# Squares added on GpSimd before the LayerNorm sum, and a weight split moved behind the last residual

## Chip, cores and metric

One core of one Trainium2 chip runs the whole program. The metric is the device time of one execution in microseconds (us), smaller is better. Times are a median of several executions; the rows come from one more execution, taken by the hardware profiler. All data are 32-bit floats.

## What is computed

One step of a two-layer decoder trunk. 288 tokens go through it side by side: 256 tokens of a prompt and 8 x 4 tokens of a sample group. Layer 0 mixes tokens with HGRN2, layer 1 with GLA, and each is followed by a squared-ReLU MLP. What matters here is the LayerNorm, of which there are four:

```
x <- LayerNorm(ALPHA * x + (1 + gate) * sublayer(h))

mu  = mean(x, -1)
xc  = x - mu
var = mean(xc * xc, -1)
out = xc * rsqrt(var + EPS) * w + b        # over D_MODEL = 2048 features
h   = out * (1 + scale) + shift            # input of the next sub-layer
```

The four norms stand behind the HGRN2 output projection (norm 0), the MLP of layer 0 (norm 1), the GLA output projection (norm 2) and the MLP of layer 1 (norm 3, whose result is the output y).

## The kernel before

**Layout.** The residual stream `z` lies in SBUF as 128 partitions x 16 blocks x 288 tokens: feature block kb on the partitions, tokens along the free axis. A mean over features is thus a sum over 16 blocks and over 128 partitions. TensorE does both: a product with a matrix of ones (`ones`) that accumulates in PSUM.

**The large products.** Every weight matrix is streamed once in tiles of 512 KB. SyncE's queue loads a tile into one of 8 slots of a ring (`raw`), waiting, in its own fixed order, until the tile that lay there has been used (line 510). ScalarE rounds the tile to `w_hi` (`cast`, line 1322), VectorE subtracts it from the tile to get the rest `w_lo` (`split`, line 1959), and TensorE computes three products of it (lines 601 to 603: hi x hi, hi x lo, lo x hi). Both run AHEAD = 3 tiles ahead of TensorE. In a step s of a stage of 32 or 64 steps, VectorE issues first `split` of tile s + 3, then the rest of the step's work; for the last three steps this is a tile of the next stage. Some slots of the ring hold tiles of the adaLN projection `in_w_ada` ("ada", "lead" tiles); TensorE multiplies them directly (`ada`, line 613) and uses eight of them as filler behind a norm.

**A norm, early part.** While the last product of a stage still runs, the norm is prepared (`early_norm`, line 2370, VectorE). GpSimd has summed the first 12 blocks of z (`feature_sum`, line 2804), TensorE has turned that into a provisional mean `mu` (line 983), and VectorE subtracts it from z in four chunks of four blocks (`center`, line 2374, 128x1152 each): chunk 0, then 1, 2 and 3 in the last three steps. Behind chunk 3 it forms `mlp_ds`, the sum of blocks 12 and 13 (line 2400). ScalarE squares each chunk into the buffer `mlp_sq` as it is centered (line 1673; of chunk 3 at first only blocks 12 and 13). In the last step of norms 0, 1 and 2 VectorE then issues one more `split`; norm 3 has none left to issue.

**A norm, last panel.** The last step of the product (`apart=True`) finishes block 14 first and block 15 1.6 us later. `last_panel` (line 2364, VectorE) adds each into z when it is finished (`residual_block`, lines 2347, 2349, 2356) and adds it into `mlp_ds` (line 2358). ScalarE squares blocks 14 and 15 (line 1673, 128x288).

**A norm, TensorE's part** (`layer_norm`, lines 985 to 1006), in this order on its queue:
- line 992: fifteen products with 32 columns of ones, one for each block of squares 0 to 14, spread over four column groups of the array, into PSUM bank 5;
- line 996: ones x `mlp_ds`, the correction of the mean, into bank 7;
- line 998: ones x the square of block 15, into bank 4;
- line 1000: ones x the partial sums of line 992, which ScalarE has copied out of bank 5 (line 1703), into bank 4 too;
- line 613 (norms 0 to 2): the first eight ada tiles as filler; in norm 3 idle products (line 1006).

VectorE takes the correction of the mean from bank 7 (line 2479), squares it (2481), computes the variance with bank 4 (2483), and begins to shift z (2471). ScalarE computes the reciprocal root, VectorE scales z (2475), ScalarE and VectorE build the next input `a_hi`, `a_lo` (1348, 1352, 1971, 1972, 2505), and TensorE's next product starts with the first `a_lo` (line 601). GpSimd applies the affine part to z (line 2815) beside that.

Semaphores that order this: `ln_centered` (chunks and blocks centered), `ln_squared` (squares done; six in each norm), `ln_parts`, `ln_dsum` (mlp_ds complete), `ln_delta`, `ln_var`. Each engine's instructions are issued in the order of its own program.

Of the kernel before, what the change touches and what calls it, by code (L numbers as in the profile page):

```python
# [22 lines left out]
ALU = mybir.AluOpType  # L23
# [7 lines left out]
T = TP + TS  # L31
# [12 lines left out]
AHEAD = 3  # L44
# [139 lines left out]
HGO = Stage(HG, 1, 32, {0: 4, 1: 4, 2: 6, 3: 2, 11: 4, 13: 4, 15: 4, 17: 4}, emptied_by="V" * 8)  # L184
MLP0 = Stage(HGO, 4, 64, {s: 8 for s in range(0, 48, 12)}, "A" * 8 + "V" * 8, lead=KB, opening=MLP_OPENING)
# [62 lines left out]
def build_program(nc, A):  # L248
# [80 lines left out]
    def S(name):  # L329
        if name not in sems:  # L330
            sems[name] = nc.alloc_semaphore(name)
        return sems[name]
# [24 lines left out]
    ln_parts, ln_parts_out = S("ln_parts"), S("ln_parts_out")  # L357
    half_done, ln_dsum, ln_delta, ln_spread = S("half_done"), S("ln_dsum"), S("ln_delta"), S("ln_spread")
    ln_squared, ln_var, ln_rstd, ln_scaled = S("ln_squared"), S("ln_var"), S("ln_rstd"), S("ln_scaled")
    y_turned, y_stored = S("y_turned"), S("y_stored")  # L360
    y_read = {"A": S("y_read_act"), "V": S("y_read_dve")}
    y_last = S("y_last")
# [218 lines left out]
    def _(pe):  # L581
# [403 lines left out]
        def layer_norm(i, filler=None):  # L985

            for c in range(4):
                pe.wait_ge(ln_squared, 6 * i + (c + 1 if c < 3 else 5))  # L990
                for j in range(4 if c < 3 else 3):
                    last = mm(b5[32 * j:32 * j + 32, 0:T], ones[:, 0:32], mlp_b["sq"][:, 4 * c + j, :], start=c == 0,  # L992
                              stop=c == (3 if j < 3 else 2), skip_group_check=True, tile_position=(0, 32 * j))
            last.then_inc(ln_parts, 1)
            pe.wait_ge(ln_dsum, i + 1)
            mm(b7[:, 0:T], ones[:, :], mlp_b["ds"][:, :], start=True, stop=True).then_inc(ln_delta, 1)
            pe.wait_ge(ln_squared, 6 * i + 6)
            mm(b4[:, 0:T], ones[:, :], mlp_b["sq"][:, KB - 1, :], start=True, stop=False)
            pe.wait_ge(ln_parts_out, i + 1)
            mm(b4[:, 0:T], ones[:, :], rstd[:, :], start=False, stop=True).then_inc(ln_var, 1)  # L1000
            if filler:
                filler(0, RING)
            else:

                for _ in range(16):
                    mm(b6[:, 0:P], ones[:, :], ones[:, :], start=True, stop=True)
# [942 lines left out]
    def _(dve):  # L1949
# [452 lines left out]
        def out_projection(st, tail, e, layer):  # L2402
            for s in range(32):
                if s == 1:
                    low_part(e, 2, o_buf[:, 8:12, :])
                for x in ((2 * s, 2 * s + 1) if s < 5 else (10,) if s == 5 else ()):
                    tail(x)
                if s >= 29:
                    early_norm(2, 5, s)
                split(st, 0, s + AHEAD)  # L2410
                if s == 5:
                    for x in range(11, 18):
                        tail(x)
                if s == 5:
                    low_part(e, 3, o_buf[:, 12:16, :])
                if s and s - 1 in GLO_DONE:
                    p = GLO_DONE.index(s - 1)
                    dve.wait_ge(tile_done, st.tile(0, s - 1) + 1)
                    if p == 0:
                        if layer:  # L2420
                            dve.wait_ge(z_ready, 2)
                    residual(st, 0, p, layer, 2, p, (b6, b7) if p == 2 else None)
                if s < 29:
                    early_norm(2, 5, s)
            last_panel(st, 0, 7, layer, 2, 2)

        def hg_out_projection():
            pn = HG_PAIRS - 1
            hg_read(pn, 6, True)
            level_mul(H, hg, pn, 8)  # L2430
            silu_mul(H, 2 * pn + 2, hg["g"][:, :, :], panel(HG, 3), HG, pn, 3)
            hg_read(pn, 7, True)
            low_part(1, 1, o_buf[:, 4:8, :])
            split(HGO, 0, 3)
            hg_read(pn, 8, True)
            hg_key_mul(pn)
            low_part(1, 2, o_buf[:, 8:12, :])
            split(HGO, 0, 4)
            hg_spread(pn)
            hg_sample_split(pn)  # L2440
            split(HGO, 0, 5)
            split(HGO, 0, 6)
            hg_scale(pn, 0)
            split(HGO, 0, 7)
            hg_scale(pn, 1)
            low_part(1, 3, o_buf[:, 12:16, :])
            split(HGO, 0, 8)
            hg_masked(pn)
            mod_update(0, 88, 1, ADA_HGO, [b7[:, 0:256]])
            for s in range(6, 32):  # L2450
                if s >= 29:
                    early_norm(0, 2, s)
                split(HGO, 0, s + AHEAD)
                if s == 22:
                    mod_update(1, 0, 1, ADA_HGO2, [b7[:, 0:256]])
                if s and s - 1 in OUT_DONE:
                    p = OUT_DONE.index(s - 1)
                    dve.wait_ge(tile_done, HGO.tile(0, s - 1) + 1)
                    residual(HGO, 0, p, 0, 2, p)
                if 7 <= s <= 10:  # L2460
                    hg_state(pn, s - 7, (b4, b5, b7, b4)[s - 7])
                if s < 29:
                    early_norm(0, 2, s)
            last_panel(HGO, 0, 7, 0, 2, 0)

        hg_out_projection()

# [73 lines left out]
        def mlp(st, e, n, layer, with_ada, last_n=False):  # L2541
            opening = isinstance(n, int) and n == 0
            for s in range(4 if opening else 0, 64):
                if last_n and s >= 61:
                    early_norm(*((1, 3) if st is MLP0 else (3, None)), s - 32)
                if not (last_n and st is MLP1 and s + AHEAD >= 64):
                    split(st, n, s + AHEAD)
                if opening and s == 6:
                    mod_update(1, *((8, 1, ADA_LN0) if with_ada else (88, 1, ADA_LN2)), [b7])
                if s % 4 == 0 and (8 if opening else 4) <= s <= 32 or opening and s == 7:  # L2550
                    p = s // 4 - 1
                    r = mlp_b["r"][:, p % 2]
                    dve.wait_ge(act_high, act_base[e] + 8 * n + p + 1)
                    step(V.tensor_tensor(r, r, r, ALU.mult))
                    V.tensor_tensor(act_lo[:, 2 * p:2 * p + 2, :], r, act_hi[:, 2 * p:2 * p + 2, :].bitcast(F32),
                                    ALU.subtract).then_inc(act_ready, 1)
                if s % 4 == 0 and s > 32:
                    if s == 36:
                        dve.wait_ge(z_ready, 1 if st is MLP0 else 3)
                    dve.wait_ge(tile_done, st.tile(n, s - 1) + 1)  # L2560
                    residual(st, n, s // 4 - 1, layer, 5, s // 4 - 9)
                if with_ada and s == 54:
                    mod_update(1, 16 * n + 16, 2, ADA_MLP0 + n, [b6[:, 0:256], b6[:, 256:512]])
                if last_n and 32 <= s < 61:
                    early_norm(*((1, 3) if st is MLP0 else (3, None)), s - 32)
            if last_n:
                last_panel(st, n, 15, layer, 5, 1 if st is MLP0 else 3)
            else:
                dve.wait_ge(tile_done, st.tile(n, 63) + 1)
                residual(st, n, 15, layer, 5, 7)  # L2570
# [203 lines left out]
    def _(pool):  # L2774
# [21 lines left out]
        def feature_sum(i, before):  # L2796
# [9 lines left out]
                        step(add)  # L2806
            add.then_inc(ln_sum, 1)

        def affine(i):

            for n, (first, last_kb) in enumerate(PIECES):
                pool.wait_ge(a_float, 4 + 5 * i + n + 1)
                pool.wait_ge(a_sample, 4 + 5 * i + n + 1)
                for kb in range(first, last_kb):
                    last = nc.gpsimd.tensor_scalar(z[:, kb, :], z[:, kb, :], awb[:, 0, kb:kb + 1], awb[:, 1, kb:kb + 1],  # L2815
                                                   ALU.mult, ALU.add)
            last.then_inc(z_ready, 1)
# [2 lines left out]
            sums(H, hg, n, 0)  # L2820
        pool_steps += 8 * HG_PAIRS
        feature_sum(0, z_before[HGO])
        affine(0)
        feature_sum(1, z_before[MLP0] + 8 * (MLP0.iters - 1))
        affine(1)
        before_gla = pool_steps
        with pool.Fori(0, GLA_HEADS) as n:
            sums(G, gl, n, before_gla)
        pool_steps += 8 * GLA_HEADS
        feature_sum(2, z_before[GLO])  # L2830
        affine(2)
        feature_sum(3, z_before[MLP1] + 8 * (MLP1.iters - 1))

    block.__exit__(None, None, None)

# [68 lines left out]
```

## Time and profile before

| What | Value |
|---|---|
| Median of 3 runs | 3082.52 us (3081.77 to 3083.75) |
| The profiled execution | 3080.98 us, its span 3079.2 us |
| TensorE (PE) busy | 3015.8 us, 98% of the span |
| VectorE (DVE) busy | 1739.8 us, 57% |
| ScalarE (ACT) busy | 1310.7 us, 43% |
| GpSimd (POOL) busy | 298.3 us, 10% |
| Granted TensorE clock, mean | 0.992 of full speed |
| Read from HBM | 650.88 MB |

The span is the time from the first to the last instruction; the 1.8 us around it belong to the execution's own time. In the rows, PE is TensorE's matrix product, PEld its weight load, SPq the issuing of transfers on SyncE's queue. L992 is line 992 of the kernel. A row of the timeline has the start in us from the begin of the span, the duration in us, the engine, the line and operation, output <- inputs, shape, the number of instructions merged into it (x), and in brackets the idle time of the engine ahead of it and what ended that.

### The profile page before, as it was taken

Reading aid. Unit: us, or ns where it says so; the run is one execution under the profiler, and the core shown is the slowest. Engines: PE = TensorE matmul, PEld = TensorE weight load, DVE = VectorE, ACT = ScalarE, POOL = GpSimd, SP = SyncE. Lnnn points to the kernel's source line nnn. Section 1 sums busy time; section 2 is a strip of 40 time slices with the busy share of each in tenths; the row PEclk is TensorE's granted clock in tenths of the full one; section 3 lists DMA queues with packets and bytes.
Section 4 is the critical chain, followed back from the end, with each engine's and each line's share of the span. In section 5 each row is a group of like instructions: output and inputs, shape, how many; then the busy total and the mean of one; then the engine's idle time right before and its main releaser. Section 6 shows DMA issues by size and latency. Waiting matters only on the chain. (4 is left out here: it accounts for less than half of the span.)

```text
span 3079.2 us, 65585 instructions
## 1 busy us (share of the span) xinstructions
PE 3015.8 (98%) x26652; PEld 2834.4 (92%) x26652; DVE 1739.8 (57%) x2479; ACT 1310.7 (43%) x1723; POOL 298.3 (10%) x290
## 2 busy tenths in 40 slices
PE   7899999999999999999999999999999999999999
PEld 3689999989899999999999899998999999999998
DVE  2577766765744444444446767766664454454445
ACT  1455555553533343333333544544353343343434
POOL 0112111111300000000001402210130000000000
PEclk8999999999999999999999999999999999999999
DMA  9888888888786686776775875675575555555552
GB/s 375 279 268 262 257 269 272 272 293 265 265 282 211 212 258 211 241 242 202 259 250 169 269 239 187 188 239 197 160 250 165 164 166 166 167 167 165 165 165 79
DMA packets 541632, 685.57 MB, mean 223 GB/s; under 512 B 22225, under 2 KB 469257, under 8 KB 541065
## 3 DMA queue, kind: packets, MB, share of 16 engines
q1 hardware_dynamic: 485602, 627.59, 63.1%
q10 hardware_dynamic: 55760, 54.04, 5.4%
q8 instruction: 210, 3.44, 0.5%
q14 instruction: 60, 0.49, 0.0%
HBM read 650.88 MB, written 30.67 MB: 221 GB/s over the span
## 5 line engine op out<-in xcount | busy, mean ns | idle before, releaser
L1959 DVE TENSOR_TENSOR w_lo<-raw,w_hi 128x1024 fp32r<-128x1024 f32 x804 | 990.8, 1236 | 1148.3 <-ACT w_hi L1322 1145.0
L1322 ACT ACTIVATE w_hi<-raw 128x1024 fp32r<-128x1024 f32 x804 | 849.2, 1059 | 1487.6 <-PE main L603 1187.2
L601 PE MATMUL main<-a_hi,w_hi 128*128 128x288 f32 x4224 | 1273.6, 302 | 8.2 <-DVE a_lo L2505 7.3
L603 PE MATMUL main<-a_hi,w_lo 128*128 128x288 f32 x4224 | 1247.9, 295 | 0.0
L602 PE MATMUL main<-a_lo,w_hi 128*128 128x288 f32 x4224 | 1247.5, 295 | 0.0
L601 PEld LDWEIGHTS main<-a_hi,w_hi 128*128 128x128 f32 x4224 | 795.3, 188 | 43.2 <-issue 26.8
L602 PEld LDWEIGHTS main<-a_lo,w_hi 128*128 128x128 f32 x4224 | 795.7, 188 | 4.5 <-issue 1.9
L603 PEld LDWEIGHTS main<-a_hi,w_lo 128*128 128x128 f32 x4224 | 795.4, 188 | 0.0
L603 PE MATMUL main<-act_hi,w_lo 128*128 128x288 f32 x2048 | 604.8, 295 | 0.0
L602 PE MATMUL main<-act_lo,w_hi 128*128 128x288 f32 x2048 | 604.6, 295 | 0.0
L601 PE MATMUL main<-act_hi,w_hi 128*128 128x288 f32 x2048 | 603.7, 295 | 0.0
L601 PEld LDWEIGHTS main<-act_hi,w_hi 128*128 128x128 f32 x2048 | 384.8, 188 | 1.8 <-issue 1.6
L603 PEld LDWEIGHTS main<-act_hi,w_lo 128*128 128x128 f32 x2048 | 384.6, 188 | 0.0
L602 PEld LDWEIGHTS main<-act_lo,w_hi 128*128 128x128 f32 x2048 | 384.5, 188 | 0.1
L613 PE MATMUL bank<-raw,c_t 128*32 128x256 f32 x3072 | 200.5, 395 | 20.2 <-DMA raw<-in_w_ada 18.5
L613 PEld LDWEIGHTS bank<-raw,c_t 128*32 128x32 f32 x3072 | 88.3, 111 | 101.2 <-DMA raw<-in_w_ada 42.6
L2804 POOL TENSOR_TENSOR mu<-z 128x288 f32<-128x288 f32 x4 | 4.3, 1067 | 1606.5 <-DVE z L2339 1606.5
L2784 POOL TENSOR_TENSOR hg_suf<-hg_suf,hg_pre 128x256 f32<-128x256 f32 (+1 forms) x64 | 55.6, 869 | 548.7 <-ACT hg_x L1436 548.7
L2815 POOL TENSOR_SCALAR z<-z,awb 128x288 f32<-128x288 f32 x48 | 78.5, 1650 | 87.1 <-ACT ln_h L1348 87.1
L2325 DVE SCALAR_TENSOR_TENSOR z<-main,mod,z 128x256 f32<-128x256 f32 x150 | 65.2, 476 | 5.1 <-PE main L603 5.1
L2784 POOL TENSOR_TENSOR gl_suf<-gl_suf,gl_pre 128x256 f32<-128x256 f32 (+1 forms) x32 | 38.6, 1207 | 294.8 <-ACT gl_x L1436 294.8
L2804 POOL TENSOR_TENSOR mu<-mu,z 128x288 f32<-128x288 f32 x40 | 46.1, 1153 | 193.1 <-DVE z L2339 191.5
(331 smaller groups left out, 2028.7 us busy)
## 6 DMA issues: line engine op xcount, KB each, us to landing
raw<-in_w_ada SPq DMA_DIRECT2D x384, 512.0 KB, 4.8
raw<-in_w_up SPq DMA_DIRECT2D x256, 512.0 KB, 4.7
raw<-in_w_down SPq DMA_DIRECT2D x256, 512.0 KB, 3.6
raw<-in_hg_w_in SPq DMA_DIRECT2D x128, 512.0 KB, 6.5
raw<-in_gla_w_in SPq DMA_DIRECT2D x100, 512.0 KB, 4.4
raw<-in_hg_w_out SPq DMA_DIRECT2D x32, 512.0 KB, 7.9
gl_s<-in_state_gla ACTq DMA_DIRECT2D x32, 512.0 KB, 5.6
out_new_gla_sample<-gl_s ACTq DMA_DIRECT2D x32, 512.0 KB, 4.5
```

The costliest lines, as they stand in the source:

```text
L601: mm(out, hi, x_hi[:, kb, :], start=kb == 0, stop=False)
L602: mm(out, hi, x_lo[:, kb, :], start=False, stop=False)
L603: last = mm(out, lo, x_hi[:, kb, :], start=False, stop=kb == KB - 1)
L613: last = mm(bank[32 * j:32 * j + 32, col:col + 256], c_t[:, NSEQ * kb:NSEQ * kb + 32], raw[:, slot, j * 256:(j + 1) * 256], start=first, s ...
L1322: F(w_hi[:, st.split_slot(g)].rearrange("p k n -> p (k n)"), raw[:, slot, :], ACT.Copy).then_inc(hi_ready, 1)
L1959: V.tensor_tensor(w_lo[:, s].rearrange("p k n -> p (k n)"), raw[:, slot, :], w_hi[:, s].rearrange("p k n -> p (k n)").bitcast(F32), ALU.su ...
L2325: V.scalar_tensor_tensor(out=z[:, kb, 0:TP], in0=one[:, 0:TP], scalar=mod[:, layer, gate * KB + kb, 0:1], in1=z[:, kb, 0:TP], op0=ALU.mult ...
L2784: nc.gpsimd.tensor_tensor(suf1, suf1, last_of(pre2), ALU.add).then_inc(pool_step, 1)
L2804: add = nc.gpsimd.tensor_tensor(mu[:, :], first, z[:, kb, :], ALU.add)
L2815: last = nc.gpsimd.tensor_scalar(z[:, kb, :], z[:, kb, :], awb[:, 0, kb:kb + 1], awb[:, 1, kb:kb + 1], ALU.mult, ALU.add)
```

## The change

For each norm, GpSimd adds the squares of chunk 1 and then of chunk 2 onto those of chunk 0, in place, in two instructions of 128x1152. TensorE first sums blocks 12, 13 and 14 (three products), then waits for GpSimd's second addition (`ln_added`) and sums the four blocks that hold the sums (four products). In norms 0, 1 and 2, the split that VectorE issued in the last step ahead of the last panel is issued behind the last panel.

```diff
-            for c in range(4):
-                pe.wait_ge(ln_squared, 6 * i + (c + 1 if c < 3 else 5))
-                for j in range(4 if c < 3 else 3):
-                    last = mm(b5[32 * j:32 * j + 32, 0:T], ones[:, 0:32], mlp_b["sq"][:, 4 * c + j, :], start=c == 0,
-                              stop=c == (3 if j < 3 else 2), skip_group_check=True, tile_position=(0, 32 * j))
+            pe.wait_ge(ln_squared, 6 * i + 5)
+            for j in range(3):
+                mm(b5[32 * j:32 * j + 32, 0:T], ones[:, 0:32], mlp_b["sq"][:, 12 + j, :], start=True, stop=False,
+                   skip_group_check=True, tile_position=(0, 32 * j))
+            pe.wait_ge(ln_added, 2 * i + 2)
+            for j in range(4):
+                last = mm(b5[32 * j:32 * j + 32, 0:T], ones[:, 0:32], mlp_b["sq"][:, j, :], start=j == 3, stop=True,
+                          skip_group_check=True, tile_position=(0, 32 * j))
             last.then_inc(ln_parts, 1)
...
+        def add_squares(i):
+
+            for c in (1, 2):
+                pool.wait_ge(ln_squared, 6 * i + c + 1)
+                nc.gpsimd.tensor_tensor(mlp_b["sq"][:, 0:4, :], mlp_b["sq"][:, 0:4, :], mlp_b["sq"][:, 4 * c:4 * c + 4, :], ALU.add
+                                        ).then_inc(ln_added, 1)
+                pool.wait_ge(ln_added, 2 * i + c)
...
         feature_sum(0, z_before[HGO])
+        add_squares(0)
         affine(0)
```

`add_squares(i)` stands in the same way behind `feature_sum(i, ...)` of the other three norms. The split, shown for the HGRN2 output projection (the GLA projection and the MLP of layer 0 have the same edit):

```diff
-                split(HGO, 0, s + AHEAD)
+                if s < 31:
+                    split(HGO, 0, s + AHEAD)
...
             last_panel(HGO, 0, 7, 0, 2, 0)
+            split(HGO, 0, 31 + AHEAD)
```

## Rows read from the trace of the kernel before

**Rows 1.** Timeline of norm 0, TensorE
```profile
791.67 2.14 PE L992 MATMUL bank<-mlp_sq,ones 128*32 128x288 f32 x30
793.74 0.75 PE L996 MATMUL bank<-mlp_ds,ones 128*128 128x288 f32 x2
...
795.39 3.66 PE L613 MATMUL bank<-raw,c_t 128*32 128x256 f32 x64
...
800.81 0.40 PE L601 MATMUL main<-a_hi,w_hi 128*128 128x288 f32 x1 [1.76 <-DVE a_lo L2505]
```

**Rows 2.** Timeline of norm 0, VectorE
```profile
787.68 1.35 DVE L2374 TENSOR_TENSOR z<-z,mu 128x1152 f32<-128x1152 f32 x1
789.14 0.46 DVE L2400 TENSOR_TENSOR mlp_ds<-z 128x288 f32<-128x288 f32 x1
789.80 1.23 DVE L1959 TENSOR_TENSOR w_lo<-raw,w_hi 128x1024 fp32r<-128x1024 f32 x1 [0.20 <-ACT w_hi L1322]
...
791.78 0.46 DVE L2358 TENSOR_TENSOR mlp_ds<-mlp_ds,z 128x288 f32<-128x288 f32 x1
...
793.11 0.46 DVE L2358 TENSOR_TENSOR mlp_ds<-mlp_ds,z 128x288 f32<-128x288 f32 x1
794.53 0.46 DVE L2479 TENSOR_SCALAR mu<-bank 128x288 f32<-128x288 f32 x1 [0.96 <-PE bank L996]
```

**Rows 3.** Timeline of norm 0, ScalarE: squares of chunks 1 and 2
```profile
786.42 2.21 ACT L1673 ACTIVATE mlp_sq<-z 128x1152 f32<-128x1152 f32 x2
```

**Rows 4.** Timeline of norm 3, VectorE and TensorE
```profile
3047.00 3.90 DVE L2374 TENSOR_TENSOR z<-z,mu 128x1152 f32<-128x1152 f32 x3
...
3055.25 0.20 DVE L2356 TENSOR_TENSOR z<-z,zs 128x32 f32<-128x32 f32 x1
...
3057.07 0.46 DVE L2358 TENSOR_TENSOR mlp_ds<-mlp_ds,z 128x288 f32<-128x288 f32 x1
...
3058.13 0.75 PE L996 MATMUL bank<-mlp_ds,ones 128*128 128x288 f32 x2
```

**Rows 5.** Timeline, GpSimd's additions beside VectorE's splits
```profile
757.43 0.81 POOL L2804 TENSOR_TENSOR mu<-mu,z 128x288 f32<-128x288 f32 x1
757.47 1.85 DVE L1959 TENSOR_TENSOR w_lo<-raw,w_hi 128x1024 fp32r<-128x1024 f32 x1 [1.07 <-ACT w_hi L1322]
...
770.39 1.71 POOL L2804 TENSOR_TENSOR mu<-mu,z 128x288 f32<-128x288 f32 x1
```

**Rows 6.** Timeline behind norm 0: one GpSimd operation and VectorE beside it
```profile
807.01 3.92 POOL L2815 TENSOR_SCALAR z<-z,awb 128x288 f32<-128x288 f32 x1
...
809.29 1.34 DVE L2475 TENSOR_TENSOR z<-z,rstd 128x1152 f32<-128x1152 f32 x1
```

**Rows 7.** Timeline in the HGRN2 stage: GpSimd addition, VectorE reading PSUM
```profile
643.33 0.73 POOL L2784 TENSOR_TENSOR hg_suf<-hg_suf,hg_pre 128x256 f32<-128x256 f32 x1 [3.01 <-ACT hg_x L1436]
...
643.65 0.31 DVE L2132 COPY_PREDICATED hg_near<-masks,bank 128x128 f32<-128x128 uint8 x1
```

**Rows 8.** Timeline of SyncE's queue around norm 0
```profile
785.14 6.25 SPq L510 DMA_DIRECT2D raw<-in_w_ada  x3
796.09 0.38 SPq L510 DMA_DIRECT2D raw<-in_w_up  x1
```

**Rows 9.** The page, part 6: transfers, KB each, median us to landing
```profile
raw<-in_w_ada SPq DMA_DIRECT2D x384, 512.0 KB, 4.8
```

**Rows 10.** A stretch with a gap: busy us of PE, PEld, DVE, ACT, POOL; PEclk
```profile
694.75:698.16 3.41, 1.75 (x10) 1.30 (x9) 2.33 (x2) 3.22 (x4) 0.00 (x0) 0.88 0.48 159
```

**Rows 11.** Timeline of TensorE behind that gap
```profile
697.60 0.44 PE L602 MATMUL main<-a_lo,w_hi 128*128 128x288 f32 x1
697.84 0.44 PE L603 MATMUL main<-a_hi,w_lo 128*128 128x288 f32 x1
...
701.01 0.29 PE L602 MATMUL main<-a_lo,w_hi 128*128 128x288 f32 x1
701.14 0.29 PE L603 MATMUL main<-a_hi,w_lo 128*128 128x288 f32 x1
```

More of the change, by code:

```diff
@@ L359, in build_program @@
     ln_squared, ln_var, ln_rstd, ln_scaled = S("ln_squared"), S("ln_var"), S("ln_rstd"), S("ln_scaled")
+    ln_added = S("ln_added")
     y_turned, y_stored = S("y_turned"), S("y_stored")
@@ L2409, in out_projection @@
                     early_norm(2, 5, s)
-                split(st, 0, s + AHEAD)
+                if s < 31:
+                    split(st, 0, s + AHEAD)
                 if s == 5:
@@ L2425, in out_projection @@
             last_panel(st, 0, 7, layer, 2, 2)
+            split(st, 0, 31 + AHEAD)
         def hg_out_projection():
@@ L2452, in hg_out_projection @@
                     early_norm(0, 2, s)
-                split(HGO, 0, s + AHEAD)
+                if s < 31:
+                    split(HGO, 0, s + AHEAD)
                 if s == 22:
@@ L2545, in mlp @@
                     early_norm(*((1, 3) if st is MLP0 else (3, None)), s - 32)
-                if not (last_n and st is MLP1 and s + AHEAD >= 64):
+                if not (last_n and (st is MLP1 and s + AHEAD >= 64 or s == 63)):
                     split(st, n, s + AHEAD)
@@ L2567, in mlp @@
                 last_panel(st, n, 15, layer, 5, 1 if st is MLP0 else 3)
+                if st is MLP0:
+                    split(st, n, 63 + AHEAD)
             else:
@@ L2822, in _ @@
         feature_sum(0, z_before[HGO])
+        add_squares(0)
         affine(0)
         feature_sum(1, z_before[MLP0] + 8 * (MLP0.iters - 1))
+        add_squares(1)
         affine(1)
@@ L2830, in _ @@
         feature_sum(2, z_before[GLO])
+        add_squares(2)
         affine(2)
         feature_sum(3, z_before[MLP1] + 8 * (MLP1.iters - 1))
+        add_squares(3)
     block.__exit__(None, None, None)
```

## The prediction, made before the changed kernel ran

> **What bounds the kernel now.** The busy shares of the page come first: TensorE is busy in nearly all of the span, so elsewhere than in the norms the change must add or take TensorE's idle time to count, and it touches nothing there. Then the timeline of one norm, engine by engine. On TensorE the fifteen products of squares are 30 records that start at 791.67 and are followed by line 996 at 793.74 [rows 1]: 2.07 us, 0.069 for a record. The reader is to see that all of this is on the path: nothing else is left for TensorE, and its next large product waits for `a_lo`, at the end of the chain from line 996. On VectorE, `mlp_ds` is complete at 793.11 + 0.46 = 793.57 [rows 2], only 0.17 us before line 996 starts. So two chains end there side by side, and a shorter sum alone gains little. VectorE's is late because a split of 1.23 us stands ahead of the first residual. In norm 3, without that split, the second L2358 starts at 3057.07 and line 996 at 3058.13 [rows 4]. Norms 1 and 2 have the same rows as norm 0, 894.54 and 1433.94 us later; norm 3 is alone.
>
> Last I looked at what GpSimd and VectorE do to each other, since GpSimd is idle in the norms now and gets work there. An addition of 128x288 lasts 0.81 us undisturbed, and 1.71 when it is issued during a split [rows 5]. And the split that is issued 0.04 us behind such an addition lasts 1.85 us in place of 1.23 [rows 2, 5]: it is held for 0.62, and goes on 0.14 us before GpSimd's recorded end. A third row shows who gets in: a GpSimd operation issued at 807.01 ends at 810.93, 0.30 us behind the last of several VectorE operations in close succession, which ends at 810.63 [rows 6]. So an addition with SBUF operands and a VectorE operation with two SBUF inputs exclude each other for their whole length, and a gap of about 0.1 us on VectorE is enough for GpSimd to begin.
>
> **The change, part by part.**
>
> *Fewer products.* Fifteen products become seven: 16 records less, 1.10 us, in each norm. Three of the seven can run as soon as block 14 is squared.
>
> *The split moved.* In norm 0 the second L2358 starts 1.44 us behind line 992's start (793.11 - 791.67); in norm 3, where line 996 starts 2.07 behind line 992 too, line 992 starts at 3056.06 and the second L2358 1.01 behind it. So the move frees 0.43 us there. Then line 996 would start at 793.14 + 0.05, 0.55 us earlier, and in norm 3 also 0.55 earlier (3057.07 + 0.46 + 0.05 against 3058.13): the dsum caps the gain, not the 1.10. But the split now lies between the last L2358 and L2479. It can begin at about 793.05 and frees VectorE 1.14 later, at 794.2, against L2479 at 794.53 now: the gain left in norms 0 to 2 is 0.3 us each. Best case of the whole change: 3 x 0.3 + 0.55 = 1.5 us gained.
>
> The moved split also releases a slot of the ring. SyncE issues three ada loads up to 791.4, the last when this split has ended at 791.03, and the next at 796.09 [rows 8]. That last load carries the eighth tile of the filler. It will be issued some 3 us later in the best case and 6.5 in the forecast below, and lands 4.8 us behind [rows 9]. The filler takes 3.66 us for its eight tiles, and TensorE then waits until 800.81 [rows 1], which moves with the norm, to 803.8. Issued at 797.6, the tile lands at 802.4 and its eighth of the filler ends at 802.9: 0.9 us of cover is left, so I price it at nothing. Should it land 1.7 us later still, it would cost 0.8.
>
> *The two additions.* No row shows one of 128x1152. From below: 0.81 us, if size were free. From above: four times that, 3.24. Two rows differ in size, 0.73 for 256 elements and 0.81 for 288 [rows 5, 7]: 0.0025 us an element, 0.81 + 864 x 0.0025 = 3.0. As 0.01 us of rounding moves this by 0.27, I take 2.8, near the upper end. The Trainium skill (GPSIMD Engine Reference, Elementwise, side-by-side cycle accounting) gives 4497 ns for 2048 elements, so an estimate of 2.5 for 1152; the sum by it would be 2.2 us smaller over the four norms.
>
> The squares of chunks 1 and 2 are done at about 787.55 and 788.63 [rows 3]. At 787.6 VectorE is in a split, with chunk 3's subtraction close behind, until 789.03. Its next operation, L2400, comes at 789.14 [rows 2]: in that gap the first addition begins. VectorE gets back in 2.8 - 0.28 = 2.5 us later (0.14 less at either end, as in rows 5), at 791.5. L2400 runs to 792.0. The second addition begins there and holds until 794.5. Queued on VectorE behind L2400 are the two residual blocks. Their first operations (L2347, L2349) read PSUM and one SBUF tensor and pass, L2356 (z and zs, both SBUF) is held to 794.5. The first L2358 then starts at 794.7 against 791.78, 2.9 late, the second 1.33 later as now, line 996 at 796.5 against 793.74: 2.8 late. The moved split adds 0.2 in front of L2479. Who waits: ScalarE for its two squares, TensorE for `mlp_ds`, then the whole chain. **Each of norms 0 to 2: 3.0 us longer.** TensorE's own wait for `ln_added` (794.6) ends earlier than this and costs nothing beyond it.
>
> Norm 3: chunks 1 to 3 are centered without a break until 3050.90 [rows 4]. Additions 3050.9 to 3053.4, L2400 to 3053.9, then to 3056.4. L2356, issued at 3055.25, is held 1.1 us; the second L2358 starts at 3057.9 against 3057.07, line 996 at 3058.4 against 3058.13: **0.3 us longer**.
>
> That VectorE operations with a PSUM input pass: one of 128x128 lasts 0.31 us in the midst of an addition [rows 7]. The Trainium skill (SBUF, State Buffer, Who interferes with whom) has the rule that a DVE instruction with at most one SBUF input does not contend; by that rule, the trace agrees. If L2347 were held as well, each norm would take 0.6 us more, 2.4 in all.
>
> *The clock.* Now TensorE hardly rests in a norm. Afterwards it is idle from 791.7 to 795, then works for less than 2 us up to the filler. In one stretch of this kind, TensorE was busy 1.75 of 3.41 us [rows 10], and behind it the products are 0.24 us apart, at the lower of the two levels (1.2 against 2.4 GHz), and 0.13 apart from 701 on [rows 11]: 14 products, 1.5 us. Between nothing and 1.5 for each of norms 0 to 2; part of it would fall into the filler, which has cover. I take 0.5 each: 1.5 us.
>
> **Sum:** 3 x 3.0 + 0.3 + 1.5 = 10.8 us. The profiled execution, 3080.98, would become 3091.8; the median of the runs shown stands 1.54 above it, so 3082.52 + 10.8 = 3093.3.
>
> **Rivals.**
>
> *A, the forecast:* 0.68. Its own range: an addition of 3.24 us adds 0.88 to each norm, 3.5 in all, one of 2.4 takes 3.2 away, the clock adds 3 or takes 1.5: 3089 to 3098.
>
> *B, one-way:* VectorE is not held, only GpSimd, and TensorE waits for `ln_added` in place of the sum. For it: rows 6 and the 1.71 show GpSimd held for long; a hold of VectorE is shown only up to 0.62. Against it: exactly that 1.85. Additions 789.03 to 794.4, four products (8 x 0.069), line 996 at 795.05: 1.3 us late in three norms; in norm 3 they end at 3056.3, in time, and 0.55 is gained. 3 x 1.3 - 0.55 = 3.4: 3085.9. Chance 0.10.
>
> *C, the other side, not slower:* the additions are done beside the rest. Place: between the end of chunk 3's subtraction and the second L2358. It decides by the length of an addition: up to about 1.1 us, both holds fit into VectorE's waits for the two halves of the product, and at 1.4 the gain is used up; above that `mlp_ds` gets late. The best case above, 1.5 us gained: 3081.0. For it speaks only that the price of size is not shown. Chance 0.14.
>
> *D, more of everything:* long additions, and the lower clock at the start of each following product, and the eighth ada tile late: 9.3 + 3.5 + 4.5 + 0.8, up to 3101. Chance 0.08.
>
> That the change does not do what it says is little: the seven products and their waits stand in the diff; 14 records must be seen in place of 30.
>
> **Numbers.** 0.2% is 6.2 us, about what a measurement of this kernel can tell from no change. The likeliest case gives 3093.3. The range reaches from B to the upper end of A, 3084 to 3098; it leaves out C and most of D. Slower by over 0.2%: nearly all of A, and D, 0.73. Within: B, C and a rest of A with additions of 2.3 us and a clock that holds, 0.26. Faster by over 0.2%: no case gives it, 0.01.
>
> **What would show it.** Line 992 with 56 records in place of 120. In norms 0 to 2, GpSimd additions of 2.7 to 2.9 us, with the first recorded from 787.6 to about 791.7 because it waits; L2400 of some 2.8 us in place of 0.46, L2356 of about 2 us in place of 0.19; line 996 2.8 us later behind the last large product. In norm 3, line 996 0.3 later. Behind the norms, some products 0.24 apart. Wrong would be: L2400 and L2356 at their old length with TensorE idle before the four products (B), or line 996 at 0.5 us behind the dsum's old place (C).

## The result, and the profile after

The changed kernel takes 3099.29 us, the median of 6 runs (3094.53 to 3100.52), against 3081.81 for the kernel before, also 6 runs (3080.72 to 3083.75): ratio 1.0057, 95% interval [1.0046, 1.0067]. It is 17.5 us slower; the forecast was 10.8 us slower with an upper end of 3098. The direction was right, and so was the main mechanism: additions on GpSimd hold VectorE. The size was not, and the result lies 1.3 us above the range. The profiled execution took 3100.51 us, its span is 3098.7 us, and the lines are some higher than before (L2374 is now L2378, L2400 L2404, L2356 L2360, L2358 L2362, L996 L1000, L2479 L2487, L601 L602).

Part 1 of the page after, and the one new group of its part 5 (busy us, mean ns; idle before it):

```profile
PE 3021.0 (97%) x26588; PEld 2835.2 (91%) x26588; DVE 1757.5 (57%) x2479; ACT 1310.9 (42%) x1723; POOL 317.5 (10%) x298
...
L2823 POOL TENSOR_TENSOR mlp_sq<-mlp_sq 128x1152 f32<-128x1152 f32 x8 | 25.5, 3185 | 60.1 <-ACT mlp_sq L1677 59.8
```

TensorE has 64 records less and yet 5.2 us more of busy time (3015.8 before): something made its work slower. The other 14.3 us of the 19.5 by which the span grew are idle time. VectorE's busy time grew by 17.7 us with the same 2479 instructions: held instructions count as busy.

The timeline of norm 0 after, VectorE and GpSimd, answers to [rows 2]:

```profile
787.36 6.38 POOL L2823 TENSOR_TENSOR mlp_sq<-mlp_sq 128x1152 f32<-128x1152 f32 x2 [15.55 <-ACT mlp_sq L1677]
787.40 3.87 DVE L2378 TENSOR_TENSOR z<-z,mu 128x1152 f32<-128x1152 f32 x1
791.37 2.69 DVE L2404 TENSOR_TENSOR mlp_ds<-z 128x288 f32<-128x288 f32 x1
...
794.71 0.19 DVE L2360 TENSOR_TENSOR z<-z,zs 128x32 f32<-128x32 f32 x1
794.94 0.46 DVE L2362 TENSOR_TENSOR mlp_ds<-mlp_ds,z 128x288 f32<-128x288 f32 x1
```

Two instructions of VectorE are held: chunk 3's subtraction, 3.87 us in place of 1.35, and `mlp_ds`, 2.69 in place of 0.46. The first addition is issued 0.04 us ahead of the subtraction and gets in; the second, already waiting, gets into the 0.10 us between the subtraction's end (791.27) and L2404. L2360 is not held.

TensorE in the same norm, against [rows 1]:

```profile
795.43 0.70 PE L992 MATMUL bank<-mlp_sq,ones 128*32 128x288 f32 x3 [3.98 <-ACT mlp_sq L1677]
...
797.51 1.33 PE L1000 MATMUL bank<-mlp_ds,ones 128*128 128x288 f32 x2
798.63 1.17 PE L1002 MATMUL bank<-mlp_sq,ones 128*128 128x288 f32 x2
799.59 1.17 PE L1004 MATMUL bank<-rstd,ones 128*128 128x288 f32 x2
800.68 3.66 PE L614 MATMUL bank<-raw,c_t 128*32 128x256 f32 x64
...
806.10 0.40 PE L602 MATMUL main<-a_hi,w_hi 128*128 128x288 f32 x1 [1.76 <-DVE a_lo L2513]
```

Seven products of squares take 2.08 us (795.43 to 797.51), as long as fifteen did before (2.07). The product behind them takes 1.33 us in place of 0.75. So all of it ran at about half speed. The same in a table by stretches (length; busy us and records of PE, PEld, DVE, ACT, POOL; granted clock; DMA share; GB/s):

```profile
788.40:791.81 3.41, 3.05 (x23) 2.81 (x22) 3.31 (x2) 1.52 (x2) 3.33 (x2) 1.00 0.56 159
791.81:795.22 3.41, 0.00 (x0) 0.00 (x0) 3.31 (x5) 0.46 (x2) 1.94 (x1) 0.79 0.00 0
795.22:798.63 3.41, 3.20 (x17) 1.45 (x18) 2.54 (x6) 1.01 (x3) 0.00 (x0) 0.50 0.00 0
798.63:802.04 3.41, 3.41 (x33) 1.85 (x35) 2.08 (x4) 0.65 (x2) 0.00 (x0) 0.71 0.54 154
...
805.45:808.86 3.41, 2.76 (x14) 2.41 (x15) 3.38 (x4) 2.40 (x4) 3.41 (x2) 0.79 1.03 406
808.86:812.27 3.41, 3.41 (x21) 3.41 (x20) 3.31 (x5) 2.73 (x5) 2.17 (x3) 0.70 1.02 363
```

TensorE does nothing in the second of these stretches; the clock falls within it (0.79) and is at the lower level in the whole of the third (0.50 is 1.2 GHz). It comes back within the fourth, and falls once more behind the wait for `a_lo`. Before, it was 1.00 in every stretch of the three norms.

**Where the time lies.** Take the start of chunk 0's subtraction as a mark in each norm. The distances from mark to mark, in us, of the profiled executions:

| Kernel | norm 0 to 1 | 1 to 2 | 2 to 3 | 3 to the end | Clock lost in norms 0, 1, 2 |
|---|---|---|---|---|---|
| before | 894.5 | 539.4 | 830.4 | 36.2 | 0, 0, 0 |
| after | 901.3 | 547.6 | 835.2 | 36.2 | 5.2, 5.2, 1.6 us |

The last column is (1 - granted clock) x 40 us, over the 40 us that begin 10 us behind the mark; as the clock is read to 0.01, it is good to 0.2 us. The change costs 6.8, 8.2, 4.8 and less than 0.1 us. These are single executions. The forecast was 3.5 for each of the first three and 0.3 for norm 3.

### The profile page after: what moved, and what is told of

The parts are those of the page before. It is cut to its first block and busy times, and to the rows that moved or that the text cites. A ratio compares the mean times of both kernels' runs of the same rounds, so it can differ in the third digit from the quotient of the medians.

```text
span 3098.7 us, 65470 instructions
## 1 busy us (share of the span) xinstructions
PE 3021.0 (97%) x26588; PEld 2835.2 (91%) x26588; DVE 1757.5 (57%) x2479; ACT 1310.9 (42%) x1723; POOL 317.5 (10%) x298
## 3 DMA queue, kind: packets, MB, share of 16 engines
q8 instruction: 210, 3.44, 0.5%
## 5 line engine op out<-in xcount | busy, mean ns | idle before, releaser
L602 PE MATMUL main<-a_hi,w_hi 128*128 128x288 f32 x4224 | 1273.5, 302 | 7.8 <-DVE a_lo L2513 6.8
L602 PEld LDWEIGHTS main<-a_hi,w_hi 128*128 128x128 f32 x4224 | 795.6, 188 | 43.1 <-issue 26.8
L602 PE MATMUL main<-act_hi,w_hi 128*128 128x288 f32 x2048 | 603.6, 295 | 0.0
L602 PEld LDWEIGHTS main<-act_hi,w_hi 128*128 128x128 f32 x2048 | 385.0, 188 | 1.8 <-issue 1.6
L614 PE MATMUL bank<-raw,c_t 128*32 128x256 f32 x3072 | 203.5, 400 | 17.7 <-DMA raw<-in_w_ada 16.2
```

What stands on the lines that cost most here:

```text
L602: mm(out, hi, x_hi[:, kb, :], start=kb == 0, stop=False)
L614: last = mm(bank[32 * j:32 * j + 32, col:col + 256], c_t[:, NSEQ * kb:NSEQ * kb + 32], raw[:, slot, j * 256:(j + 1) * 256], start=first, s ...
```

## The experiments

Four batches, each with its own median of the kernel before: 3080.07 us (13 runs) for the first three kernels below, 3079.98 (20) for the next four, 3080.69 (12) for the one with seven products and idle ones, 3080.39 (21) for the other three.

**The split moved, nothing else.** `add_squares` and the seven products are left out.

> Only the split of norms 0, 1 and 2 is moved behind the last panel; fifteen products, no addition on GpSimd. Theory H (the additions hold VectorE, and the lower clock follows): the kernel before within 1.5 us, 3080 to 3083; line 996 at about its old place (793.7 in norm 0), since the fifteen products set it. Rival S (the moved split and the late eighth ada tile cost the time): 5 us slower or more, 3087 and up.

3080.16 us, ratio 1.0003 [0.9994, 1.0013]. In norm 0 its timeline reads:

```profile
788.65 2.14 PE L992 MATMUL bank<-mlp_sq,ones 128*32 128x288 f32 x30
...
789.67 0.46 DVE L2358 TENSOR_TENSOR mlp_ds<-mlp_ds,z 128x288 f32<-128x288 f32 x1
...
790.72 0.75 PE L996 MATMUL bank<-mlp_ds,ones 128*128 128x288 f32 x2
```

The second L2358 now starts 1.02 us behind line 992 (1.44 in [rows 1, 2]; 1.01 was forecast), and line 996 still 2.07 behind it: with fifteen products TensorE is the limit. The moved split alone neither costs nor gives anything that the time shows. Rival S falls.

**The additions and the seven products, with the split at its old place.**

> Only the additions and the seven products; the split stays ahead of the last panel. Theory H: the whole loss is there, and the split of 1.23 us now lies on VectorE's path between L2400 and the first residual block, so about 1.1 us more in each of three norms: 3100 to 3104. Rival S: the time of the kernel before, 3080 to 3085. Rival B (TensorE waits for the additions, VectorE is not held): as the changed kernel, 3095 to 3100, with L2400 at 0.46 us.

3100.95 us, ratio 1.0067 [1.005, 1.0083], 20.9 us above before. In norm 0:

```profile
791.91 2.69 DVE L2404 TENSOR_TENSOR mlp_ds<-z 128x288 f32<-128x288 f32 x1
```

L2404 is held as in the changed kernel, so rival B falls, and with it S: the whole loss is there. Of the 3.3 us that the split was to add in its old place, 3.4 are seen, but the two intervals overlap (the changed kernel's ends at 1.0067, this one begins at 1.005).

**The changed kernel, with TensorE kept at work.** Ahead of line 992:

```diff
+            pe.wait_ge(ln_squared, 6 * i + 3)
+            for _ in range(16):
+                mm(b5[:, 0:P], ones[:, :], ones[:, :], start=True, stop=True)
```

> The changed kernel with 16 idle products (ones x ones, 128x128) on TensorE between the last large product and line 992 of each norm, which fill about 3.6 of the 4.0 us that it waits there in norms 0 to 2; in norm 3 they may cost 1 to 2.5 us, since TensorE waits only 1 us there. Theory H with a clock share of half: no half-clock stretch behind norms 0 to 2, line 996 about 3.5 us late in place of 4.1, the next large product about 3.7 late in place of 5.6 to 6.7: 3081.8 + 11 + 1.5, about 3094. If the clock costs nothing: 3099 to 3102. If the clock is all of what the forecast missed: 3091.

3095.12 us, ratio 1.0049 [1.0032, 1.0065], so 15.1 us above before where the changed kernel is 17.5 above. Its timeline of norm 0:

```profile
792.51 3.73 PE L992 MATMUL bank<-ones 128*128 128x128 f32 x32
...
798.03 0.75 PE L1003 MATMUL bank<-mlp_ds,ones 128*128 128x288 f32 x2 [0.18 <-DVE mlp_ds L2365]
...
805.24 0.40 PE L602 MATMUL main<-a_hi,w_hi 128*128 128x288 f32 x1 [1.82 <-DVE a_lo L2516]
```

The idle products fill the time of the hold, and everything behind them has its full-speed length. The mark is at 779.62, so the first large product comes at 25.62, against 22.13 before (800.81 - 778.68) and 27.70 after (806.10 - 778.40). Of the 5.6 us in norm 0, 3.5 are the hold of VectorE and 2.1 the clock ahead of that product. The distances are 898.5, 544.1, 835.1, 38.8: 4.0, 4.7 and 4.7 longer than before, and 2.6 in norm 3, where the idle products themselves lie on the path. Without that, it would be 12 to 13 us slower than before. The idle products kept the clock at 1.00 in norms 0 and 1; in norm 2 1.6 us were lost all the same.

**Additions whose result nobody reads.** Fifteen products as before, GpSimd adds into the unused `mlp_r`, and TensorE waits for GpSimd only behind the norm's filler (of this edit one line is shown, cut at its end):

```diff
-                nc.gpsimd.tensor_tensor(mlp_b["sq"][:, 0:4, :], ...
+                nc.gpsimd.tensor_tensor(mlp_b["r"].rearrange("p a b t -> p (a b) t"), ...
```

> The two additions of a norm write to a buffer that nobody reads, TensorE sums fifteen blocks as before and waits for the additions only behind its filler; the split is moved. Theory H (an addition holds VectorE): chunk 3's subtraction still lasts 3.9 us and L2400 2.7, the second L2358 is 3.4 us late in norms 0 to 2; TensorE has twelve of its products to do in the wait, so the lower clock may come less often: 12 to 18 us slower than before. Rival B (TensorE waits for the sums): nobody waits for GpSimd, so within 1 us of before.

3094.69 us, ratio 1.0046 [1.0029, 1.0063]:

```profile
787.24 6.40 POOL L2821 TENSOR_TENSOR mlp_r<-mlp_sq 128x1152 f32<-128x1152 f32 x2 [15.55 <-ACT mlp_sq L1675]
787.28 3.87 DVE L2376 TENSOR_TENSOR z<-z,mu 128x1152 f32<-128x1152 f32 x1
791.25 2.70 DVE L2402 TENSOR_TENSOR mlp_ds<-z 128x288 f32<-128x288 f32 x1
791.26 1.66 PE L993 MATMUL bank<-mlp_sq,ones 128*32 128x288 f32 x24
...
796.68 1.33 PE L997 MATMUL bank<-mlp_ds,ones 128*128 128x288 f32 x2 [0.66 <-DVE mlp_ds L2360]
```

VectorE's two holds are the same, 3.87 and 2.70, though no product needs the sums. Rival B, a loss that lies in TensorE's wait for `ln_added`, falls as the main cause. The time is 14.7 us above before, 2.8 less than the changed kernel. Twelve products at 791.26 do not keep the clock: line 997 has the long 1.33 all the same.

**Writes in place of additions.** The same kernel with GpSimd setting `mlp_r` to zero twice, instead of adding.

> As e5_dead_adds, but the two GpSimd instructions of 128x1152 are memsets: they write to the same buffer and read nothing. If it is the reading of SBUF that excludes VectorE's operations with two SBUF inputs: chunk 3's subtraction 1.36 us and L2400 0.46 as before, and the time of before within 1 us. If any GpSimd instruction on SBUF holds VectorE: held for the memset's length, twice, so 3 to 12 us slower.

3079.41 us, ratio 1.0002 [0.9992, 1.0011]:

```profile
785.09 2.19 POOL L2821 MEMSET mlp_r<- 128x1152 f32 x2 [15.53 <-ACT mlp_sq L1675]
785.15 1.35 DVE L2376 TENSOR_TENSOR z<-z,mu 128x1152 f32<-128x1152 f32 x1
786.61 0.46 DVE L2402 TENSOR_TENSOR mlp_ds<-z 128x288 f32<-128x288 f32 x1
```

A GpSimd operation of the same tile at the same place costs nothing when it only writes: the subtraction keeps its 1.35 us in the midst of it. It is the reading that excludes VectorE. The Trainium skill (SBUF, State Buffer, "SBUF: two separate sides") says so: a VectorE operation with two SBUF inputs contends only with a GpSimd operation that reads SBUF, and the one that starts first has the port for its whole instruction. By that rule the trace agrees.

**Each addition in four pieces of 128x288.**

> The changed kernel with each addition cut into four of 128x288 (0.81 us each by rows of before). Theory H says that the hold is one instruction long: chunk 3's subtraction waits 0.6 us at most in place of 2.5, L2400 under 0.8 more; but GpSimd is then held by VectorE in turn, its last addition ends at 795 or later, and TensorE waits for it: 4 to 10 us slower than before, so 7 to 13 faster than the changed kernel. If the hold lasts as long as GpSimd has queued work, the time of the changed kernel, 15 us or more slower than before.

3093.84 us, ratio 1.0043 [1.0029, 1.0057]. The pieces let VectorE in between (chunk 3's subtraction takes 1.99 us in place of 3.87), but each later operation with two SBUF inputs waits for one:

```profile
785.57 7.77 POOL L2824 TENSOR_TENSOR mlp_sq<-mlp_sq 128x288 f32<-128x288 f32 x8 [15.55 <-ACT mlp_sq L1677]
785.61 1.99 DVE L2378 TENSOR_TENSOR z<-z,mu 128x1152 f32<-128x1152 f32 x1
...
789.23 0.82 DVE L2360 TENSOR_TENSOR z<-z,zs 128x32 f32<-128x32 f32 x1
790.09 1.10 DVE L2362 TENSOR_TENSOR mlp_ds<-mlp_ds,z 128x288 f32<-128x288 f32 x1
...
793.39 0.69 PE L996 MATMUL bank<-mlp_sq,ones 128*32 128x288 f32 x8 [2.12 <-POOL mlp_sq L2824]
```

Here GpSimd itself ends last (793.34), and TensorE waits for it: case B, reached by giving VectorE the better turn. The median is 13.9 us above before, outside the 4 to 10 that I expected; the pieces gain less than I gave them, though the hold is one instruction long as theory H had it. The profiled execution was one of the lower ones of its five (3091.88).

**One addition.** Only chunk 1 is added; TensorE sums eleven blocks.

> The changed kernel with only chunk 1 added: one addition a norm, eleven products. Theory H: chunk 3's subtraction is held 2.5 us, L2400 is not, so the second L2358 is 0.9 us late in norms 0 to 2, line 996 about 0.8, and TensorE's wait is too short to lower its clock; norm 3 gains 0.3: 2 to 4 us slower than before. If loss goes with the number of additions: 8 to 9 us slower.

3084.80 us, ratio 1.0016 [1.0006, 1.0026], 4.8 us slower:

```profile
789.05 2.69 POOL L2825 TENSOR_TENSOR mlp_sq<-mlp_sq 128x1152 f32<-128x1152 f32 x1 [15.55 <-ACT mlp_sq L1680]
789.10 3.86 DVE L2381 TENSOR_TENSOR z<-z,mu 128x1152 f32<-128x1152 f32 x1
793.06 0.46 DVE L2407 TENSOR_TENSOR mlp_ds<-z 128x288 f32<-128x288 f32 x1
```

This row gives the price of one addition by itself: 2.69 us, and a hold of 2.51. The clock stays at 1.00 in all three norms of this execution. The time is 0.8 us above what theory H gave: the first large product comes 1.3 us later in norm 0 (23.46 from the mark), not 0.8. One hold costs about 1.6 us a norm, two cost 5.8: with the second, TensorE's wait for the square of block 14 grows from 1.75 us here to 3.98, and the clock falls in it.

**The first addition behind chunk 3's subtraction**, which is the order that the prediction worked with:

```diff
         def add_squares(i):
 
+            pool.wait_ge(ln_centered, 6 * i + 4)
             for c in (1, 2):
```

> The changed kernel, but GpSimd's first addition also waits for chunk 3's subtraction, so that it can't be issued ahead of it. It is the case that the prediction worked with. Theory (the hold of chunk 3's subtraction is the part that the prediction missed, and a part of 0.5 to 0.7 us a norm): the subtraction has 1.35 us again in place of 3.87, mlp_ds's first operation about 2.8, the second addition starts behind it and one residual operation (L2360) is held for 1 to 2 us; line 996 comes 2.6 to 3.1 us later than before instead of 3.5, and the kernel takes 3096 to 3099 us. Rival (the order of the first two makes no difference, since the two holds add up the same): the first L2362 and the time stay within 0.2 us a norm of the changed kernel, 3099.

3094.85 us, ratio 1.0051 [1.0037, 1.0065]: 14.5 us above before, 3.0 less than the changed kernel. Norm 0, its mark at 775.98:

```profile
786.41 5.46 POOL L2824 TENSOR_TENSOR mlp_sq<-mlp_sq 128x1152 f32<-128x1152 f32 x2 [17.02 <-DVE z L2378]
786.44 2.97 DVE L2404 TENSOR_TENSOR mlp_ds<-z 128x288 f32<-128x288 f32 x1
...
790.05 1.87 DVE L2360 TENSOR_TENSOR z<-z,zs 128x32 f32<-128x32 f32 x1
791.95 0.46 DVE L2362 TENSOR_TENSOR mlp_ds<-mlp_ds,z 128x288 f32<-128x288 f32 x1
```

L2404 of 2.97, L2360 of 1.87 and the first L2362 at 15.97 from the mark, 2.87 later than before (13.10): the prediction's 2.8, 2 and 2.9. In the changed kernel it stands at 16.54, so the order that I had missed costs 0.57 us a norm. The rival, that the order makes no difference, falls. Three times 0.57 are 1.7 of the 3.0 us; with the shorter wait (3.42 us) less clock is lost too, 3.6, 3.6 and 1.6 us in the three norms. The median is 1.2 us under the range that I gave, in a batch whose kernel before was 1.4 us faster than beside the changed kernel.

**Seven products and no additions.** The squares of chunks 1 and 2 are left out of the variance; nothing holds VectorE.

> The changed kernel without GpSimd's additions: TensorE sums blocks 12, 13, 14 and 0 to 3, nothing else; the squares of chunks 1 and 2 are left out of the variance. It has the fewer products and the moved split, and no hold of VectorE. Theory T (TensorE's clock falls because TensorE waits for VectorE's late chain, not because the sum has fewer products): no half clock behind the norms, line 996 some 0.3 to 0.5 us earlier, mlp_ds as its cap: 3078.5 to 3080 against 3080 before, 0 to 1.5 faster. Rival U (fewer products in the norm are enough to lower the clock): products 0.24 apart behind some norms and 1 to 4 us slower.

3082.18 us, ratio 1.0007 [0.9998, 1.0016]. It should have been 0 to 1.5 us faster by theory T and 1 to 4 slower by rival U; it is 1.8 slower, and the interval does not exclude no change. The stretches behind norm 0:

```profile
793.32:796.73 3.41, 3.13 (x56) 1.46 (x48) 3.27 (x6) 2.14 (x5) 0.00 (x0) 1.00 0.73 237
796.73:800.14 3.41, 1.95 (x9) 1.95 (x10) 3.34 (x5) 3.17 (x5) 3.40 (x3) 0.77 1.00 337
800.14:803.55 3.41, 3.41 (x22) 3.41 (x21) 3.34 (x5) 2.12 (x5) 2.40 (x2) 0.73 1.01 386
```

Theory T falls as it was put: with no late chain at all, the clock is at the lower level for some 3 us behind norms 0 and 1 (1.6 us lost in each; none behind norm 2). In the four profiled kernels with fifteen products in norms 0 to 2 and nothing that holds VectorE (before, the moved split, the memsets, and the last one below) it is at 1.00 in all twelve. TensorE has 1.1 us less of work here and waits 0.36 us more in each norm, for `mlp_ds`; the run does not tell the two apart. The distances are 894.2, 541.3, 830.0 and 35.9. In norm 0 the first large product came at 21.70 from the mark, 0.43 earlier than before, and the slow products were made up for by less waiting later in the stage (0.6 us of TensorE's idle time from 50 us behind the mark on, against 1.3); in norm 1 they were not, and the distance is 1.9 us longer. The full gain that the change was able to bring, without the price of its additions, is thus not 1.5 us but nothing that this measurement shows.

**The same with sixteen idle products** in norms 0 to 2, as soon as chunk 2 is squared.

> The kernel with seven products and no additions (squares of chunks 1 and 2 left out of the variance), and in norms 0 to 2 sixteen products of ones x ones ahead of line 992, as soon as chunk 2 is squared. Without them the half clock appeared for 3.41 us behind norms 0 and 1, and the kernel took 3082.2 us against 3080.4. Theory (the eight products that fell away had kept TensorE at work before its chain, and the clock is their price): no product behind the norms 0.24 apart for more than two in a row, first subtraction of norm 1 to that of norm 2 539 us in place of 541.3, and 3078.5 to 3080.5 us in all. Rival (the 1.8 us of that kernel had nothing to do with the clock): the half clock is gone and the time stays at 3082.

3090.01 us, ratio 1.0029 [1.0019, 1.004]. The run cannot decide, by its construction: without a hold there is no gap for the idle products. They took 3.73 us from 789.52, ahead of line 992, and put the first large product 2.6 us later than before in norm 0. The clock was at 1.00 in all three norms, but the time can't tell theory from rival. Far behind norm 1, in the GLA stage, there is a spell at the lower level, across these two stretches:

```profile
2117.56:2120.97 3.41, 1.86 (x8) 1.76 (x9) 2.58 (x5) 0.00 (x0) 0.00 (x0) 0.82 1.04 380
2120.97:2124.38 3.41, 3.41 (x18) 2.08 (x17) 1.72 (x3) 1.06 (x1) 0.00 (x0) 0.68 0.91 289
```

It can't be laid to the edit: the kernel before has such a spell at the same place (it begins 444 us behind the mark of its norm 1, here 447):

```profile
2114.70:2118.10 3.40, 2.17 (x12) 2.09 (x13) 2.58 (x6) 0.00 (x0) 0.00 (x0) 0.88 1.06 398
2118.10:2121.50 3.40, 3.40 (x16) 1.38 (x15) 1.39 (x2) 1.06 (x1) 0.00 (x0) 0.62 1.06 402
```

The kernel of the next experiment, which is the kernel before up to norm 3, has none there (1.00 from 2113 to 2140). So one such spell more or less in a single execution, 1.7 us of clock, shows little about an edit. This kernel has a second one, 14 us behind the first (0.50 from 2133.4 to 2136.8), and before has none at that place. Its distance from norm 1 to norm 2 is 6.9 us longer, of which 2.6 were put in at the norm; of the rest, 2.9 are more idle time of TensorE between the first large product and the next mark.

**VectorE adds instead, in norm 3 only.** There it has nothing to do for over 3 us ahead of the first half of the last product, so the two additions go behind its `mlp_ds`, and TensorE sums seven blocks:

> The kernel before, with one difference in norm 3 alone: the two additions of 128x1152 are done by VectorE behind mlp_ds, in the time in which it waits for the two halves of the last product, and TensorE sums seven blocks there. Theory (what costs is GpSimd's hold of VectorE, not the additions): VectorE does each in about 1.35 us, as the subtractions of the same shape, ends them by about 3054, before block 14 is ready, and the second L2358 and line 996 come no later; as 16 records fall away and mlp_ds is now the cap, line 996 starts up to 0.55 us earlier: 0 to 0.5 us faster than before, which the time can't show but the distance from norm 3's first subtraction to the end can (36.2 before, 35.7 to 36.2 here). Rival (the additions themselves are too late wherever they stand): norm 3 gets longer by 1 us or more.

3080.10 us, ratio 1.0001 [0.9991, 1.001]:

```profile
3050.20 2.75 DVE L2415 TENSOR_TENSOR mlp_sq<-mlp_sq 128x1152 f32<-128x1152 f32 x2
```

VectorE needs 1.38 us for what takes GpSimd 2.69, is done at 3052.95, 0.38 us before it can begin with block 14, and the distance from norm 3's mark to the end is 35.6 in place of 36.2. The theory holds, with a gain too small for the time to show. No version that I ran beats the kernel before.

## Why the prediction was wrong in size

**Right: who holds whom.** The direction, the place and the main mechanism stand. VectorE is held by GpSimd's additions, in norms 0 to 2; the unread additions cost most of it and the writes nothing.

**Right: the price of an addition.** 2.8 us taken, 2.69 measured, a hold of 2.51 against 2.5 worked out. The Trainium skill's figure (GPSIMD Engine Reference, Elementwise) gave 2.5, short by 0.2.

**Failed in part: "in that gap the first addition begins".** I had it begin between chunk 3's subtraction and L2400, because VectorE was in a split when chunk 1's squares were done. But [rows 2] show the subtraction issued at 787.68, and the squares of chunk 1 done at about 787.55 [rows 3], so the addition could be issued first, at the split's end. It was, by 0.04 us. The first L2362 is 3.44 us late in place of 2.9. L2404 was as long as predicted (2.69 against 2.8), but by luck: it was the second addition that held it, not the first; L2360 had its 0.19 and not 2. Run in the predicted order, all three predicted rows came out, which shows that it was this step. Its worth: 3 x 0.57 = 1.7 us.

What decides at such an end is not settled. The trace of before has a case that went the other way, around the GpSimd operation of [rows 6], issued at 807.01:

```profile
806.60 1.50 DVE L1959 TENSOR_TENSOR w_lo<-raw,w_hi 128x1024 fp32r<-128x1024 f32 x1
808.02 1.34 DVE L2505 TENSOR_TENSOR a_lo<-ln_h,a_hi 128x1152 fp32r<-128x1152 f32 x1
...
810.74 0.33 DVE L1971 TENSOR_TENSOR ln_h<-z,c 128x128 f32<-128x128 f32 x1
```

There too the next VectorE operation is issued 0.08 us before the split ends (808.10), but it goes first, and GpSimd gets in only in the 0.11 us ahead of 810.74. The prediction, which wanted a gap for GpSimd, fits that case. In the changed kernel the split is this one, with the subtraction at 787.40 behind it:

```profile
786.26 1.22 DVE L1963 TENSOR_TENSOR w_lo<-raw,w_hi 128x1024 fp32r<-128x1024 f32 x1 [0.16 <-ACT w_hi L1326]
```

Two differences are in the records: there GpSimd had waited for 1.1 us when the split ended, here it was issued 0.12 us before the end; and there it works on one tile, here it adds two. No run was made on that.

**Failed most: "I take 0.5 each".** The clock was taken at 1.5 us in all, between nothing and 4.5. The changed kernel lost 5.2, 5.2 and 1.6 us of clock in its three norms, and against the kernel with the clock kept up in norms 0 and 1 (4.0, 4.7) its distances are longer by 2.8 and 3.5 us; norm 2 is the same within 0.1, the slower clock being there in both. So the clock costs about 6.3 us in these two executions, without what norm 2 lost in both. By the medians it is 5.0 (17.5 against 15.1 less the 2.6 of norm 3). Either is more than three times the 1.5. The error has two parts. I had the slow stretch begin at the large products of [rows 11], and the filler absorb part of it; but it began at the norm's own products, where nothing covers: the squares and line 1000 are 0.6 us longer behind the first L2362 (2.57 against 1.96), and from line 1000 to the first large product it takes 8.59 us in place of 7.07. And there was a second stretch, behind the wait for `a_lo`, which I had only in case D. I had worked out myself that TensorE would be idle from 791.7 to 795, twice as long as in [rows 10] (1.66 of 3.41 us), and yet took a third of what that row's stretch had cost. The range was too narrow for its own terms as well: 3093.3 with the longer additions (3.5) and the dearer clock (3.0) is 3099.8, not 3098, and the result would have been inside.

**Missing: what follows a norm that comes late.** With its clock kept, the kernel has its first large product 3.5 us late in each of norms 0 to 2, and its distances are 4.0, 4.7 and 4.7 longer: 2.9 us arise in the stages behind the norms. In norm 2 it is its 1.6 us of lost clock, which begins at that product, less 0.3 of idle time saved. In the stage behind norm 1, TensorE's idle time from 50 us behind the mark on is 8.1 us in the changed kernel against 6.1 before; but it is 7.2 with the split alone moved and 7.4 in the kernel that is as before up to norm 3, so perhaps 1 us of it is due to the change. Why a few us of delay bring more waiting later was not settled.

**The small terms.** The moved split was right in what it frees, 0.42 us; alone it gains nothing. In front of L2487 it was to cost 0.2; it ends at 797.87, and L2487 waits for line 1000 until 798.87, so it cost nothing. The eighth ada tile was issued by about 798.2 (797.6 forecast), and the filler ran its 64 products without a break in 3.66 us: priced at nothing, rightly. Norm 3 was to be 0.3 us longer; its line 1000 comes 0.1 later (15.22 from the mark against 15.12), its end less than 0.1. Its rows are as predicted in kind: L2404 2.75 us, L2360 held for 0.9 (1.1 forecast).

```profile
3070.46 2.75 DVE L2404 TENSOR_TENSOR mlp_ds<-z 128x288 f32<-128x288 f32 x1
...
3074.70 1.09 DVE L2360 TENSOR_TENSOR z<-z,zs 128x32 f32<-128x32 f32 x1
```

**The rivals.** B needed a VectorE that is not held, and C additions of up to 1.1 us: neither is so. C's best case, 1.5 us gained, was not reached even when the additions were taken away altogether. D had the right term (the lower clock, 4.5 us) beside wrong ones (3.24 us additions, the late ada tile), and had too small a chance for that: it was kept as a bundle, so that its one true part counted for as little as the whole.

**The sum again**, by measured terms, for the profiled executions: hold 3 x 3.5 = 10.5, clock 6.3, what the stages behind the norms add 2.9; together 19.7, where the spans differ by 19.5 us. The terms are differences of the same three traces, so that they add up is no test of them. The forecast had 9.3, 1.5 and 0 for these three, the last not being in it.

## What to carry to other kernels

An idle GpSimd is no free adder beside a VectorE on the critical path: here an addition on GpSimd that reads SBUF stopped a VectorE operation with two SBUF inputs for nearly its whole length (2.51 of 2.69 us), a gap of 0.1 us on VectorE let it in, and so did the end of a split, without a gap, in all three norms. So list every place from the moment the GpSimd operation may start, not the one you expect, and price the worst of them. When a change makes TensorE wait longer in a place where it hardly rested, price the lower clock on the uncovered products directly behind that wait first, then again behind the next wait. Work that seems wasteful in such a place may be what keeps the clock; one run here points to that and does not prove it.

## What the runs showed of the hardware

- GpSimd's addition of 128x1152 reads two tiles and takes 2.69 us by itself; a write of the same tile takes 1.10 (2.19 for two) and lets VectorE pass.
- An addition on GpSimd and a VectorE operation issued 0.03 to 0.05 us behind it: in each case looked at it was GpSimd, issued first, that got in, also where both waited for the same subtraction (786.41 and 786.44). But a GpSimd operation that has been issued and waits can be passed: the one of 807.01 was, by VectorE operations issued at 808.02 and 809.29.
- With eight small products less in a norm the clock came down behind it (0.77 and 0.73 in the stretches above), in two of three norms of one execution, with 0.36 us more of waiting ahead of the product of `mlp_ds` in each.
- Spells of some 3 us at the lower clock come and go far from any norm, from kernel to kernel, also where the programs are the same up to there: 444 us behind norm 1 the kernel before has one, and the kernel that differs from it in norm 3 alone has none.
- Sixteen idle products of 128x128 took 3.73 us, 0.23 us each, at the full clock.
